# A two-layer hybrid decoder on eight cores: the order of all engines' instructions drawn anew

**Trace summary.** The page is one execution under the profiler, slowest core; times in us unless marked ns, Lnnn a source line. Parts: engine busy times, 40 slices in busy tenths (PEclk is TensorE's granted clock), DMA queues, the critical chain, the costliest instruction groups (busy, mean ns, idle before and its releaser), DMA issues.

```text
span 1739.1 us, 25342 instructions; the slowest of 8 cores (1732.9 to 1739.1 us)
## 1 busy us (share of the span) xinstructions
PE 1645.0 (95%) x10140; PEld 775.0 (45%) x10140; DVE 1069.5 (61%) x1977; ACT 804.8 (46%) x1222; POOL 640.9 (37%) x847
## 2 busy tenths in 40 slices
PE   3888887999999999999999999999999999999998
PEld 1344433544444444454544444454444444444443
DVE  2798557786653355777766637878664434655555
ACT  1666544434468863233345663443556866211110
POOL 2778635543323331225333543253432422100000
PEclk9998689999999999999999999999999999999999
DMA  8604569615272549760451828931636403944433
GB/s 150 86 8 66 79 140 167 100 25 82 32 130 37 119 77 178 106 90 7 67 75 23 145 46 170 161 49 25 92 52 124 70 5 53 202 73 73 73 49 109
DMA packets 128677, 148.53 MB, mean 85 GB/s; under 512 B 9248, under 2 KB 96816, under 8 KB 128560
## 3 DMA queue, kind: packets, MB, share of 16 engines
q0 software_dynamic: 107168, 106.42, 42.8%
q1 hardware_dynamic: 21392, 40.50, 7.5%
HBM read 236.53 MB, written 16.78 MB: 146 GB/s over the span
## 4 chain that ended last, share of the span: by engine, by line
PE 84%; DVE 7%; POOL 4%; ACT 2%; DMA 2%; issue 1%; DVEq 0%; SPq 0%; POOLq 0%
PE ps L2173 34%; PE ps L2153 17%; PE ps L1137 13%; PE ps L2064 7%; PE ps L1907 4%; PE ps L1955 4%; DVE s_hT L1129 2%; PE ps L1508 2%; DMA s_mix<-w_in 1%; DVE s_hT L2090 1%; PE ps L2136 1%; DVE s_x L2228 0%; PE ps L1666 0%; PE ps L1120 0%; POOL s_pt L1936 0%
## 5 line engine op out<-in xcount | busy, mean ns | idle before, releaser
L2173 PE MATMUL ps<-s_hT,s_ring 128*128 128x512 bf16 x2816 | 666.4, 381 | 1.9 <-DVE s_uu L1978 1.2
L2173 PEld LDWEIGHTS ps<-s_hT,s_ring 128*128 128x128 bf16 x2816 | 261.6, 98 | 302.6 <-issue 17.4
L2153 PE MATMUL ps<-s_act,s_ring 128*128 128x512 bf16 x1408 | 338.2, 380 | 4.3 <-DVE s_act L2217 1.6
L2228 DVE TENSOR_TENSOR s_x<-s_x,ps 128x512 f32<-128x512 f32 x384 | 254.7, 684 | 77.2 <-PE ps L2153 75.4
L2200 ACT ACTIVATE s_sg<-ps 128x512 f32<-128x512 f32 x176 | 104.7, 596 | 353.1 <-PE ps L2173 352.6
L2211 DVE SCALAR_TENSOR_TENSOR s_sg<-s_sg,ps 128x512 f32<-128x512 f32 x176 | 120.6, 685 | 194.1 <-ACT s_sg L2200 193.7
L2153 PEld LDWEIGHTS ps<-s_act,s_ring 128*128 128x128 bf16 x1408 | 129.5, 98 | 152.7 <-issue 7.8
L1137 PE MATMUL ps<-s_hT,s_x 128*128 128x512 bf16 x768 | 183.7, 389 | 7.7 <-DMA s_x<-w_in 7.5
L2217 DVE SCALAR_TENSOR_TENSOR s_act<-s_sg,ps 128x512 bf16<-128x512 f32 x176 | 120.7, 686 | 78.6 <-PE ps L2173 77.6
L1137 PEld LDWEIGHTS ps<-s_hT,s_x 128*128 128x128 bf16 x768 | 75.4, 100 | 99.7 <-issue 8.5
L1925 ACT ACTIVATE s_pt<-ps,s_cF 128x1024 bf16<-128x1024 f32 (+2 forms) x116 | 97.2, 861 | 40.3 <-PE ps L1907 39.7
(11 more groups left out here) (304 smaller groups left out, 2392.2 us busy)
## 6 DMA issues: line engine op xcount, KB each, us to landing
s_ring<-ffn_w_gate POOLq DMA_DIRECT2D x22, 1024.0 KB, 15.3
s_ring<-ffn_w_up POOLq DMA_DIRECT2D x22, 1024.0 KB, 11.0
s_ring<-ffn_w_down POOLq DMA_DIRECT2D x22, 1024.0 KB, 10.6
s_x<-w_in POOLq DMA_DIRECT2D x12, 1024.0 KB, 19.0
xspill<-s_x SPq DMA_DIRECT2D x8, 1024.0 KB, 10.4
s_x<-xspill SPq DMA_DIRECT2D x8, 1024.0 KB, 10.0
out<-s_x SPq DMA_DIRECT2D x32, 256.0 KB, 5.2
s_x<-xT SPq DMA_DIRECT2D x12, 512.0 KB, 10.6
```

The costliest lines, as they stand in the source:

```text
L2153: i = e.run(e.matmul(ps[:, k, :], wd[:, jb, c * 128:(c + 1) * 128], actr[:, a % NACT, :], start=(jb == 0), stop=(jb == n - 1)))
L2173: i = e.run(e.matmul(ps[:, k, :], wt[:, c, jb * 128:(jb + 1) * 128], hT[:, S // 2, s, c, :], start=c == 0, stop=c == 7))
L2228: e.run(e.tensor_tensor(x, x, ps[:, e.bank('dn', p, S, c), :], ALU.add)).then_inc(*e.mark('xa', p, S, c))
```

**Old kernel.**

- time, median of 3 runs: 1760.06 us (1741.75 to 1944.46)
- the profiled execution: 1740.66 us
- its span, slowest core: 1739.1 us (cores 1732.9 to 1739.1)
- mean granted TensorE clock, by core: 0.972 to 0.976
- TensorE busy: 1645.0 us, 95%
- VectorE, ScalarE, GpSimd busy: 61%, 46%, 37%
- chain that ended last: PE 84%, DVE 7%, POOL 4%, ACT 2%, DMA 2%

**Reference program.**

```python
for i in range(DEPTH):                                   # DEPTH = 2
    h = rms_norm(x, norm1_w[i])
    proj = h @ w_in[i]                                   # (b, L, 2564)
    pa, pb, pc, pd = jnp.split(proj, IN_SPLITS, axis=-1)
    ya = gmlp_mixer(pa, ...)                             # A, chunks of 128
    yb = ssd_mixer(pb, ...)                              # B, chunks of 128, a state carried on
    yc = pool_mixer(pc, ...)                             # C, windows 2, 4, 8, 16
    yd = diff_attn_mixer(pd, ...)                        # D, causal, 4 heads x 2 maps
    x = x + concat([ya, yb, yc, yd]) @ w_out[i]
    h = rms_norm(x, norm2_w[i])
    x = x + (silu(h @ ffn_w_gate[i]) * (h @ ffn_w_up[i])) @ ffn_w_down[i]
```

```python
q = rms_norm(q.reshape(b, L, DA_HEADS, 2, DA_QK_DIM), q_norm_w)
```

**Change tried.** In the table of durations a transfer's size now follows its element count in four bytes, with a factor of 64 where the last dimension has fewer than 16 elements; the rate is 300 in place of 250, and the first transfer cannot begin before 3 us. `SEEDS` and `SOON` have new values. Both feed only the order. In the kernel itself the reload of the first block's slab waits for the last entry of that block's list `wo` and not for entry 7, and the operation that writes queries and keys waits for the step that makes the query weight (`par`, 0).

```diff
@@ -157,10 +157,12 @@
         return Step(0.155 + width(in_) / 960.0)
 
     def dma_start(self, out, in_):
-        n = 1
+        n = 4
         for st, cnt in out.ap:
             n *= cnt
-        return Step(0.95 if self.name == 'pool' else 0.1, kb=n * 4 / 1000.0)
+        if list(out.ap)[-1][1] < 16:
+            n *= 64
+        return Step(0.95 if self.name == 'pool' else 0.1, kb=n / 1000.0)
 
 
 class Engine:
@@ -228,7 +230,7 @@
             self.held = None
 
 
-SEEDS = (417, 7175, 4656, 713, 3269, 8418, 9923, 9834, 3002, 2771, 5218, 4970, 2575, 1209, 1255, 1382, 482, 3359)
+SEEDS = (3829, 2631, 9792, 4629, 9000, 6127, 5726, 4664, 6310, 6303, 1280, 7167)
 SHAKE, AGAIN = 3.0, 0.08
 LAT = {('pe', 'pe'): 0.0, ('pe', 'act'): 0.26, ('pe', 'dve'): 0.26, ('act', 'act'): 0.06, ('dve', 'dve'): 0.06,
        ('pool', 'pool'): 0.06}
@@ -291,7 +293,7 @@
         x = todo.pop()
         e, k, n = x
         steps = parts[e][k][n]['steps']
-        way[x] = way.get(x, 0.0) + sum(s.dur for s in steps) + sum(2.0 + s.kb / 250.0 for s in steps if s.kb is not None)
+        way[x] = way.get(x, 0.0) + sum(s.dur for s in steps) + sum(2.0 + s.kb / 300.0 for s in steps if s.kb is not None)
         r = ranks[e][k]
         urge[x] = (r[0], n) if isinstance(r, tuple) else (0, -way[x] + r - parts[e][k][n]['haste'] + jolt[x])
         for p in nexts.get(x, ()):
@@ -318,7 +320,7 @@
     value, known, own = {}, {e: {} for e in ENGS}, {e: {} for e in ENGS}
     free = {e: 0.0 for e in ENGS}
     holder, freed_by = [None] * 8, {}
-    state = {'table': None, 'mode': None, 'dma': 0.0}
+    state = {'table': None, 'mode': None, 'dma': 3.0}
 
     def draw(e, k):
         n = drawn[e][k]
@@ -436,7 +438,7 @@
                 plan.count[s.key] = value[n]
                 end = t
                 if s.kb is not None:
-                    state['dma'] = max(t, state['dma']) + s.kb / 250.0
+                    state['dma'] = max(t, state['dma']) + s.kb / 300.0
                     end = state['dma'] + 2.0
                     snap[s.key] = dict(known[e])
                 else:
@@ -545,7 +547,7 @@
     + [(li, g, S) for li, S in ((0, (2, 3)), (1, (0, 1)), (1, (2, 3))) for g in ALL]
 FB = [0, 1, 2, 3, 4, 5, 6, 7]
 M1 = [5, 4, 3, 2, 1, 0]
-SOON = {'gating': 250.0, 'pooling': 80.0, 'trunk': 30.0, 'queries': 60.0}
+SOON = {'gating': 280, 'pooling': 140, 'trunk': 200, 'queries': 40}
 HASTE = (120.0, 0.0, 0.0, 0.0)
 FIRST_M1 = [5, 4, 3, 2, 1, 0]
 
@@ -814,7 +816,7 @@
                 e.wait_ge(*e.at('qk', b, 7))
                 if B.first:
                     e.wait_ge(*e.at('mixB', b, 1, 1))
-                    e.wait_ge(*e.at('wo', b, 0, 7))
+                    e.wait_ge(*e.at('wo', b, 0, B.wo[0][-1]))
                 for half in (1, 0) if s else (0, 1):
                     cs = slice(half * 4, half * 4 + 4)
                     if s and not B.first:
@@ -1858,6 +1860,7 @@
             for d, (s, blk) in enumerate(D_ORDER):
                 S = 2 * B.h + s
                 dst = B.qT[s][:, blk % 2, :] if blk < 2 else kT[:, blk % 2, S * 512:(S + 1) * 512]
+                e.wait_ge(*e.at('par', B.li, 0))
                 e.wait_ge(*e.at('qrs', b, d))
                 e.run(e.scalar_tensor_tensor(dst, B.raws[d % 2], qnws if blk < 2 else colp[:, CP_KNW:CP_KNW + 1], B.qrss[d % 2], ALU.mult, ALU.mult)
                       ).then_inc(*e.mark('qk', b, d))
```

**Predicted.** The prediction took TensorE, busy 1645 of 1739 us, to bound the kernel. From the profiled 1740.7 us it took off 12 for the first block and added 2 for late waits: about 1731 us, range 1705 to 1762.

**Outcome.** About level: a run takes 0.46% more time than it did.

| | before | after |
|---|---|---|
| median of 20 runs | 1743.36 us | 1751.10 us |
| lowest | 1741.75 us | 1747.96 us |
| ratio, undisturbed runs, 95% interval | | 1.0046 (1.0034 to 1.0059) |
| profiled execution, span | 1740.66, 1739.1 us | 1749.13, 1747.6 us |
| TensorE busy | 1645.0 us | 1643.3 us |

The kernel became 0.46% slower. Undisturbed runs alone go into the ratio; with 20 runs the median of the kernel before is 1743 us, not the 1760 of its first three. The last two lines of the table take the cores 0 and 1, 2 and 3, 4 and 5, 6 and 7 as neighbours; of each two, the one that ends first is called the earlier core and the other the later (before: from runs of the kernel before that were made beside the last experiments, as the first 20 have no times by core).

A forecast was written before the change was run, and what follows sets the result against it.

The forecast's parts named there:

- The bound: Whole kernel: TensorE, busy 1645 us of 1739, sets the time, and the change adds no arithmetic, so the 1645 us stay.
- The added wait and the other event: Query norm's weight wait is early, tiny and costs nothing; the wait at wo names the same event as before.
- The gain in the first block: From 50 to 350 us: a fifth of 41 us idle and a tenth of 35 us clock return, about 12 us.
- The hole at 150 to 200 us: First block's worst clock, 0.67; hurrying the first slab's output projection and second norm lets feed-forward filler begin before it.
- the earlier hurry of the first slab's output projection: Largest priority change: the first slab's output projection and second norm go from 30 to 200 us of hurry.
- What is given back: Late waits were to cost 2 us against the 12 us gained; after 350 us TensorE idled only 23 us.
- No single wait decides: The waits behind TensorE's idle time were said to be many and small, so none decides alone.
- The strongest way to the other side: Early filler starves the first block's recurrence: two more windows at clock 0.67, 5 us idle, about 1778 us; slower by over 2%: 0.06.

**Why the prediction was wrong.**

The main cause of the outcome: on the later core of each two neighbours TensorE stands 6.4 to 7.0 us for one weight transfer that lands late, and runs the next matmuls at a lower clock. The order is drawn against an estimate of every duration, here called the count. In it TensorE asks for the fourth block's pooling weights at 1082.6 us, 6 us after their counted landing. On the chip 3.5 MB of other weights were issued ahead of them from 1049 to 1062 us on core 3, the slowest; 2 MB of these were still under way when the pooling weights were issued at 1067 us. Of two neighbouring cores (0 and 1, 2 and 3 and so on) one always ends later than the other, and on the later one the last of these weights land 31 us after issue. There TensorE stands 6.4 us and then runs eight matmuls in 631 ns each in place of 380, at a granted clock of 0.58 from 1100 to 1105 us; the core falls 9 us behind its neighbour in this stretch. With the v weights, the pooling weights and the three feed-forward transfers behind them counted 14 to 20 us later, so that TensorE is given other work first, the kernel took 1740.4 us in place of 1751.1, a ratio of 0.9983 (0.9972 to 0.9994) to the kernel before in place of 1.0046. The transfers landed as late as ever (30.5 us), and the wait was gone.

- *The bound.* It was said that TensorE bounds the kernel and that its 1645 us of work stay. They did: 1643.3 us busy after the change.
- *The added wait and the other event.* Said to cost nothing. The wait, added to the old streams by itself, leaves the counted order of all five queues as it was, and the reload waits for the same event. It was not timed alone.
- *The gain in the first block.* 12 us were forecast from 50 to 350 us, out of 41 us idle and 35 us of clock. It gained 5.5 us: idle 41.4 to 38.9, clock deficit 35.5 to 32.5. The hole at 150 to 200 us stayed, with a clock of 0.69 for 0.67. The direction was right and the term more than twice too large. That the earlier hurry of the first slab's output projection is what gained it was not tried by itself.
- *What is given back.* This step failed: "late waits give back 2". After 350 us TensorE idled 36.4 us in place of 23.1 on the slowest core, 13 us more. I had read the 23 us as a stretch with nothing to win and forgot that a redrawn order can lose there. The sum would have been 1740.7 - 5.5 + 13.3 = 1748.5 us; 1749.1 was the profiled execution. Of the 13 us, 6.4 are the wait for the pooling weights. Most of the rest is in the new order without this wait too: its neighbour, which did not wait, idled 29.9 us, and a core launched alone 28.8 us, against 23.3 for the old order alone.
- *No single wait decides.* This was said of the idle time of the kernel before. For the change it failed: without one wait and its neighbours in the same backlog the new order is not slower than the old one but 0.17% faster.
- *The strongest way to the other side.* It was sought in the first block, as two more windows at a low clock, with 1778 us. The kernel did turn slower, but not there: the first block improved, and the loss came from a transfer near 1090 us.
- *Reading one core.* All rows of the prediction came from the slowest core. The earlier core of each two gained a little, 1732.9 us at the median against 1734.6 before, far less than the 10 us forecast; the later ones went from 1739.0 to 1747.8, and the slowest core is the metric.

The count was a fair judge of a far worse order and a poor one of this landing. It gave 1741.9 for the old order, 1739.0 for the new one and, for the new table with the old seeds, 1774.0 us; measured were 1743.4, 1751.1 and 1781.0. It has a single rate for a core's transfers, faster than before (300 for 250), and nothing for the other cores. It has these weights landing 17 us after issue; the chip took 10.8 us (median of the two halves) on a core alone, 19.5 on the earlier and 29.4 on the later of two neighbours. The Trainium skill, in HBM Reference under Specifications (TRN2), says that the two cores of a domain share its bandwidth, and asks to benchmark a transfer-bound change with both at work. The runs agree that a core alone is served faster, 10.8 us against 19.5 and 29.4 here. That it is the neighbour and not all seven other cores is not shown, since no run took the neighbour alone away: a launch on the cores numbered 0, 2, 4 and 6 had its early and late cores as before and took 1752.5 us.

Still open: why the same core keeps the later place once it has it, what makes up the 5 to 6 us that the new order idles more after 350 us where it does not wait for these weights, and which of the seeds' or the hurries' changes put the projection there.

**What to carry to other kernels.**

Leave each weight load room for the slowest core, with the other cores at work, before the bounding engine asks for it; here 14 to 20 us of counted delay on seven transfers cost 1.1 us in the count and brought 0.6%. Compare all cores of a run, not only the slowest one: two groups among the cores, 15 us apart here, can mean that one wait is met by some and missed by the others. And when one buffer holds several tensors in turn, find the instruction that waits before you move its consumer.

**What the runs showed of the hardware.**

- The same load at the same place in the same queue (the two halves of the pooling weights, median) took 10.8 us on a core alone, 19.5 us on the earlier and 29.4 us on the later of two neighbours.
- Behind a stand of 6.4 us TensorE's granted clock was 0.58 over 5 us, and eight 128x512 matmuls took 631 ns each; on the neighbour, which did not stand, the same eight took 380 ns at 1.00.
- With the cores paired 0 and 1, 2 and 3 and so on, one of each pair ends behind the other: by 4.2 us at the median with the old order, 15.0 us with the new one, and 5.5 us with the landings counted late. Which of the two it is changes from run to run. In the profiled execution of the new order the later core, core 3, is already 6 us behind its neighbour by 353 us of the count.
- The old order takes 1743.4 us on eight cores and 1723.0 on one, the new one 1751.1 and 1724.8: 20 and 26 us of these kernels come from the other cores. Four cores took as long as eight, 1742.7 and 1752.5 us.
